# Six layer norms: statistics summed by a full matrix into all partitions

## The chip, the cores and the metric

One core of one Trainium2 chip. The time is device microseconds of one launch: median of three runs, 2749.5 us (2747.15 to 2751.34).

## The reference

Two encoder layers, each with three residual blocks that end in a layer norm, so six norms in all. T = 640 rows (512 of a prompt, 128 new frames of eight streams), D = 1024 features.

```
def layer_norm(x, g, b):
    xf = x.astype(jnp.float32)
    mu = jnp.mean(xf, axis=-1, keepdims=True)
    var = jnp.mean(jnp.square(xf - mu), axis=-1, keepdims=True)
    y = (xf - mu) * lax.rsqrt(var + LN_EPS) * g.astype(jnp.float32) + b.astype(jnp.float32)
...
def half_ffn_block(x, wg, wu, wd, g, b):
    return layer_norm(ALPHA * x + 0.5 * swiglu(x, wg, wu, wd), g, b)
...
for each layer:
    xp = half_ffn_block(xp, *ffn1)                        # norms 0 and 3
    yp, kp, vp = mixer(xp, ...)                           # attention, with input and output projections
    xp = layer_norm(ALPHA * xp + yp, ...)                 # norms 1 and 4
    xp = half_ffn_block(xp, *ffn2)                        # norms 2 and 5
```

The sample rows xs go through the same blocks beside the prompt rows xp.

## The kernel before, in words

The kernel is written engine by engine: each has its own instruction list, in the order in which it is written out, and waits on semaphores where it needs another's result. There is no planner; the order in the code is the order of the work.

The residual stream `xres` lies transposed in on-chip memory: 128 partitions by KD = 8 tiles by 640 rows, so that the features run over partitions and tiles. A mean over features is thus a sum over 8 tiles and 128 partitions. Every product takes operands split into a high and a low part: ScalarE writes the high part of a weight (`split_high`, `high`, L849 and L888), the low part is a subtraction by POOL (`split_low`, L708) or VectorE (`low`, L1204). A feed-forward block (`ffn`) computes its operands in a ring of RING = 7 buffers, numbered q; its first operand tiles q = 0 to 6 are prepared while the block before ends. Some are made from sums of weight quarters (`sums`, L1194 to L1199, four VectorE operations).

The last step of each block runs over the eight feature tiles d. In a feed-forward block TensorE computes one tile (L1706, 3.5 us); VectorE adds it to the residual (L1282), adds the tile to `zsum` (L1289) and its square, which ScalarE makes (L948), to `qsum` (L1292). In an output projection (`down`) units s = 0, 1 of a loop over i take the place of d, with lines L1626, L1159, L1164, L859 and L1167. `clear_sums` sets both sums to zero ahead of that (L1170, L1171). The last z is not added to `zsum`.

Then comes the norm. TensorE (`statistics`) turns `zsum`, then the last z, then `qsum` into a mean and a mean square per row: for each of TT = 5 groups of 128 rows a matmul with the sum as stationary operand and a column `ones` of 1/D as moving operand (L1745); the result is 128 x 5, rows over partitions. VectorE copies the mean (L1308), squares it (L1310), subtracts (var, L1317); ScalarE takes the root (L972, which loads a table first); VectorE takes the reciprocal (L1319). As the tiles need mean and 1/std along the free dimension in all partitions, VectorE puts each on diagonals of 128 x 128 blocks (L1302), and TensorE multiplies that by a matrix of ones (L1759, 512 + 128 columns), which spreads it over all partitions into PSUM, `spread_ps`. From there VectorE centres each tile k (L1328) and scales it (L1335) into one of two buffers `sq`; ScalarE applies g and b, once as the high part of the next operand (L978, L980) and once as the new `xres` (L981). The first product of the next block waits for the first high part.

In norms 1, 2 and 4 (`split`) a feed-forward block follows: VectorE's low parts q = 0 to 2 stand ahead of the last residual sum, q = 3 to 6 inside `norm`; ScalarE's high parts q = 0 to 2 are done by the last tile but one and q = 3 to 6 behind the last square. Norms 0 and 3 lead to an input projection, whose weights POOL splits meanwhile. Norm 5 is the last one: TensorE transposes each finished tile (L1979), ScalarE copies it out (L990) and SP stores it.

Of the kernel before, what the change touches and what calls it, by code (L numbers as in the profile page):

```python
# [22 lines left out]
def hybrid_encoder_step(nc, io):  # L23
# [62 lines left out]
    STEP = 8  # L86
    LOADS = 2 + (4 + KH) * (SETS - 1) + KH
# [42 lines left out]
    with ExitStack() as ctx:  # L130
# [17 lines left out]
        ones = sb("ones", [P, 1])  # L148
# [10 lines left out]
        diag = big[:, 2:4, :]  # L159
# [27 lines left out]
        mean, mean2, var, std, rstd = (sb(n, [P, TT]) for n in ("mean", "mean2", "var", "std", "rstd"))  # L187
# [71 lines left out]
        mean_copied = sem("mean_copied")  # L259
# [4 lines left out]
        diag_done = sem("diag_done")  # L264
        spread = sem("spread")
# [427 lines left out]
        def _(pool):  # L693
# [5 lines left out]
            nc.gpsimd.memset(ones[:], 1.0 / D).then_inc(s_const, 1)  # L699
            nc.gpsimd.memset(eps[:], EPS).then_inc(s_const, 1)  # L700
            nc.gpsimd.memset(one[:], 1.0).then_inc(s_const, 1)
            pool.wait_ge(s_const, 4)
# [142 lines left out]
        def _(act):  # L845
# [5 lines left out]
            def down_step(n, i, kt_next, norm):  # L851
                for s in range(2):
                    split_high(s, n + 1, kt_next)
                    square_of(n, i, s, norm)

            def square_of(n, i, s, norm):
                act.wait_ge(out_taken[s], n + 2)
                act.wait_ge(qsum_done, i * 2 + (norm * (KD + 1) + 1))
                nc.scalar.activation(sq[:, s, :], row(xres, i * 2 + s), ACT.Square).then_inc(sq_done, 1)  # L859

            def down(base, norm, f):
                with act.Fori(0, DOWN - 1) as i:
                    down_step(i + base, i, KD, norm)
                high(f, 0)
                square_of(base + DOWN - 1, DOWN - 1, 0, norm)
                high(f, 1)
                high(f, 2)
                square_of(base + DOWN - 1, DOWN - 1, 1, norm)
                for q in range(3, RING):
                    high(f, q)  # L870
# [27 lines left out]
            def ffn(f, finish):  # L898
# [39 lines left out]
                def down_step(g, d):  # L938
# [4 lines left out]
                    if g == SETS - 1:  # L943
                        L = NORM_OF[f]
                        act.wait_ge(f_dn, KD * (SETS * f + g) + d + 1)
                        act.wait_ge(h_lo, DP * (f + 1))
                        act.wait_ge(qsum_done, L * (KD + 1) + max(d, 1))
                        nc.scalar.activation(sq[:, d % 2, :], xres[:, d, :], ACT.Square).then_inc(sq_done, 1)  # L948
                        finish(d)
# [10 lines left out]
            def to_ffn(f):  # L960
                def finish(d):
                    if d == KD - 3:
                        for q in range(3):
                            high(f, q)
                    if d == KD - 1:
                        for q in range(3, RING):
# [174 lines left out]
        def _(dve):  # L1141
# [11 lines left out]
            def down_step(n, i, first, norm, final=False, between=None):  # L1153
                for s in range(2):
                    if s and between:
                        between()
                    z = row(xres, i * 2 + s)
                    dve.wait_ge(mm_done[s], n + 2)
                    nc.vector.scalar_tensor_tensor(out=two(z), in0=two(z), scalar=ALPHA if first else 1.0,  # L1159
                                                   in1=out2(s), op0=ALU.mult, op1=ALU.add).then_inc(out_taken[s], 1)  # L1160
                    if not (final and s == 1):
                        dve.wait_ge(out_taken[s], n + 2)
                        dve.wait_ge(zsum_done, i * 2 + (norm * KD + s + 1))
                        nc.vector.tensor_tensor(zsum, zsum, z, ALU.add).then_inc(zsum_done, 1)  # L1164
                    dve.wait_ge(sq_done, i * 2 + (norm * KD + s + 1))
                    dve.wait_ge(qsum_done, i * 2 + (norm * (KD + 1) + s + 1))
                    nc.vector.tensor_tensor(qsum, qsum, sq[:, s, :], ALU.add).then_inc(qsum_done, 1)  # L1167

            def clear_sums():
                nc.vector.memset(zsum, 0.0).then_inc(zsum_done, 1)  # L1170
                nc.vector.memset(qsum, 0.0).then_inc(qsum_done, 1)  # L1171

            def down(base, first, norm, f):
                clear_sums()
                with dve.Fori(0, DOWN - 1) as i:
                    down_step(i + base, i, first, norm)
                sums(f, 0, 0)

                def between():
                    sums(f, 1, 0)  # L1180
                    for q in range(3):
                        low(f, q)
                down_step(base + DOWN - 1, DOWN - 1, first, norm, final=True, between=between)
# [38 lines left out]
            def ffn(f, base):  # L1222
# [52 lines left out]
                def down_step(g, d):  # L1275
# [3 lines left out]
                    if g == SETS - 1 and d == 0:  # L1279
                        clear_sums()  # L1280
# [4 lines left out]
                    if g == SETS - 1:  # L1285
                        if d < KD - 1:
                            dve.wait_ge(f_dn, n + 1)
                            dve.wait_ge(zsum_done, L * KD + d + 1)
                            nc.vector.tensor_tensor(zsum, zsum, z, ALU.add).then_inc(zsum_done, 1)  # L1289
                        dve.wait_ge(sq_done, L * KD + d + 1)  # L1290
                        dve.wait_ge(qsum_done, L * (KD + 1) + d + 1)
                        nc.vector.tensor_tensor(qsum, qsum, sq[:, d % 2, :], ALU.add).then_inc(qsum_done, 1)  # L1292
                        if f == 1 and d in (3, 4):
                            sums(f + 1, d - 3, 0)
                        if f == 1 and d == KD - 2:
                            for q in range(3):
                                low(f + 1, q)
# [3 lines left out]
            def on_diagonals(i, stat):  # L1301
                nc.vector.tensor_tensor(diag[:, i, :].rearrange("p (j n) -> p j n", n=P),  # L1302
                                        ident[:].unsqueeze(1).to_broadcast([P, TT, P]),
                                        stat[:].unsqueeze(2).to_broadcast([P, TT, P]), ALU.mult).then_inc(diag_done, 1)

            def norm(L, last=False, split=None):
                dve.wait_ge(mean_done, L + 1)
                nc.vector.tensor_copy(mean[:], ps[:, 6, 0:TT]).then_inc(mean_copied, 1)  # L1308
                dve.wait_ge(mean_copied, L + 1)
                nc.vector.tensor_tensor(mean2[:], mean[:], mean[:], ALU.mult).then_inc(m2_done, 1)  # L1310
                on_diagonals(0, mean)
                if split:
# [697 lines left out]
```

## Time and profile before

| | |
|---|---|
| median of three runs | 2749.5 us |
| the profiled execution's own time | 2754.45 us |
| its span | 2752.7 us |
| TensorE busy | 2586.0 us, 94% of the span |
| VectorE busy | 1745.7 us, 63% |
| ScalarE busy | 1184.1 us, 43% |
| POOL busy | 359.7 us, 13% |

The page gives for each engine the time in which it had an instruction running. Such shares are means over stages with different limits. What one place costs is read from its timeline: which instruction starts when, and what it waited for. The granted clock (PEclk) is TensorE's: 1.00 is 2.4 GHz, 0.50 is 1.2 GHz, and a number between them is a mean over a stretch with both.

### The profile page before, as it was taken

What the parts mean: (1) busy time and instruction counts of PE and PEld (TensorE: products, weight loads), DVE (VectorE), ACT (ScalarE), POOL (GpSimd) and SP (SyncE); (2) the same over time, 40 slices, a digit from 0 to 9 for tenths busy, and PEclk for the clock granted to TensorE, in tenths of its full rate; (3) what the DMA queues carried; (4) which work ended last, traced back from release to release, by engine and by line L of the source; (5) the groups of instructions that cost most, each with busy time, mean ns of one, the idle gap of its engine ahead of it and who ended that gap; (6) DMA issues with size and microseconds to landing.
All of it is one profiled execution on the core that took longest, in us unless ns stands there. A gap on an engine that the chain in (4) does not pass through costs nothing.

```text
span 2752.7 us, 47292 instructions
## 1 busy us (share of the span) xinstructions
PE 2586.0 (94%) x17816; PEld 2423.4 (88%) x17816; DVE 1745.7 (63%) x3061; ACT 1184.1 (43%) x2273; POOL 359.7 (13%) x406
## 2 busy tenths in 40 slices
PE   6999999998888899999989999999987998999998
PEld 6999998997557799999979999987874697999997
DVE  6766667112656876666787666673855577766666
ACT  5444444323542554444465444443254525444444
POOL 4000000433312200000010000012246221000000
PEclk9999999999999899999989999999999998999998
DMA  2323322233393122222213222222130621222222
GB/s 93 107 96 111 106 82 62 71 113 110 114 314 129 58 81 85 77 90 80 77 31 97 73 85 85 82 57 49 51 93 13 152 61 62 93 62 77 85 77 62
DMA packets 260480, 241.05 MB, mean 88 GB/s; under 512 B 13777, under 2 KB 235201, under 8 KB 260289
## 3 DMA queue, kind: packets, MB, share of 16 engines
q1 hardware_dynamic: 260288, 238.47, 28.1%
q8 instruction: 123, 2.02, 0.3%
q14 instruction: 69, 0.56, 0.1%
HBM read 223.46 MB, written 14.98 MB: 87 GB/s over the span
## 4 chain that ended last, share of the span: by engine, by line
PE 81%; issue 5%; DVE 4%; ACT 4%; POOL 3%; DMA 2%; SPq 0%; DVEq 0%; POOLq 0%; ACTq 0%
PE ps L1695 37%; PE ps L1706 21%; PE ps L1626 12%; PE ps L1636 1%; PE ps L1795 1%; DMA raw<-in_ffn_w_up 1%; PE ps L1808 1%; PE ps L1785 1%; PE ps L1852 1%; POOL xbl L731 1%; PE ps L1838 1%; PE ps L1868 1%; PE ps L1759 1%; PE ps L1889 1%; ACT wh L888 1%
## 5 line engine op out<-in xcount | busy, mean ns | idle before, releaser
L1695 PE MATMUL ps<-xbh,wh 128*128 128x320 f32 x1392 | 432.5, 311 | 21.5 <-issue 21.5
L1695 PE MATMUL ps<-xbl,wh 128*128 128x320 f32 x1392 | 431.8, 310 | 0.0
L1695 PE MATMUL ps<-xbh,wl 128*128 128x320 f32 x1392 | 431.2, 310 | 0.0
L1695 PE MATMUL ps<-xbl,whx 128*128 128x320 f32 x1008 | 311.7, 309 | 0.0
L1695 PE MATMUL ps<-xbh,whx 128*128 128x320 f32 x1008 | 311.6, 309 | 0.0
L1695 PE MATMUL ps<-xbh,wlx 128*128 128x320 f32 x1008 | 311.5, 309 | 0.0
L1282 DVE SCALAR_TENSOR_TENSOR xres<-xres,ps 128x640 f32<-128x640 f32 x192 | 157.5, 820 | 233.6 <-PE ps L1706 233.6
L708 POOL TENSOR_TENSOR wl<-raw,wh 128x1024 fp32r<-128x1024 f32 x56 | 141.1, 2521 | 1162.2 <-ACT wh L849 1162.2
L1695 PEld LDWEIGHTS ps<-xbh,wh 128*128 128x128 f32 x1392 | 264.5, 190 | 22.5 <-issue 22.5
L1695 PEld LDWEIGHTS ps<-xbl,wh 128*128 128x128 f32 x1392 | 264.3, 190 | 0.0
L1695 PEld LDWEIGHTS ps<-xbh,wl 128*128 128x128 f32 x1392 | 264.1, 190 | 0.0
L888 ACT ACTIVATE wh<-s_buf 128x512 fp32r<-128x512 f32 x224 | 140.5, 627 | 171.5 <-PE ps L1706 139.7
L888 ACT ACTIVATE whx<-raw 128x512 fp32r<-128x512 f32 (+1 forms) x228 | 139.3, 613 | 165.4 <-PE ps L1706 86.3
L1204 DVE TENSOR_TENSOR wl<-raw,wh 128x512 fp32r<-128x512 f32 (+1 forms) x228 | 153.6, 674 | 86.8 <-ACT wh L888 76.1
L888 ACT ACTIVATE wh<-raw 128x512 fp32r<-128x512 f32 (+1 forms) x228 | 139.6, 614 | 149.7 <-PE ps L1706 101.9
L1204 DVE TENSOR_TENSOR wlx<-raw,whx 128x512 fp32r<-128x512 f32 (+1 forms) x228 | 154.1, 679 | 75.5 <-ACT whx L888 74.2
L1706 PE MATMUL ps<-hh,wh 128*128 128x320 f32 x800 | 183.8, 310 | 13.1 <-DVE xres L1282 7.4
L1695 PEld LDWEIGHTS ps<-xbh,wlx 128*128 128x128 f32 x1008 | 189.6, 188 | 0.0
L1695 PEld LDWEIGHTS ps<-xbl,whx 128*128 128x128 f32 x1008 | 189.2, 188 | 0.0
L1695 PEld LDWEIGHTS ps<-xbh,whx 128*128 128x128 f32 x1008 | 189.2, 188 | 0.0
L1626 PE MATMUL ps<-xh,wh 128*128 128x320 f32 x800 | 183.0, 310 | 2.5 <-POOL wl L708 2.0
L1706 PE MATMUL ps<-hl,wh 128*128 128x320 f32 x800 | 183.0, 309 | 0.0
(296 smaller groups left out, 5616.3 us busy)
## 6 DMA issues: line engine op xcount, KB each, us to landing
raw<-in_ffn_w_gate SPq DMA_DIRECT2D x44, 1024.0 KB, 5.4
raw<-in_ffn_w_up SPq DMA_DIRECT2D x44, 1024.0 KB, 5.4
raw<-in_ffn_w_down SPq DMA_DIRECT2D x80, 512.0 KB, 3.5
a_kc<-in_cache_a_k SPq DMA_DIRECT2D x16, 1024.0 KB, 5.4
a_vc<-in_cache_a_v SPq DMA_DIRECT2D x16, 1024.0 KB, 5.2
raw<-in_a_w_in SPq DMA_DIRECT2D x24, 512.0 KB, 3.8
raw<-in_b_w_in SPq DMA_DIRECT2D x16, 512.0 KB, 3.8
skewed<-tab SPq DMA_DIRECT2D x16, 328.0 KB, 6.0
```

The source lines that it names most:

```text
L708: nc.gpsimd.tensor_tensor(wl[s][:, 0:kt, :], raw[s][:, 0:kt, :], wh[s][:, 0:kt, :].bitcast(F32), ALU.subtract).then_inc(w_lo[s], 1)
L731: nc.gpsimd.tensor_tensor(x_block(xbl, k), x_res(k), x_block(xbh, k).bitcast(F32), ALU.subtract).then_inc(xl_ready, 1)
L888: nc.scalar.activation(high_of(q)[:, 0:tiles_of(q), :], weights_of(q), ACT.Copy).then_inc(f_hi, 1)
L1204: nc.vector.tensor_tensor(low_of(q)[:, 0:k, :], weights_of(q), high_of(q)[:, 0:k, :].bitcast(F32), ALU.subtract).then_inc(f_lo, 1)
L1282: nc.vector.scalar_tensor_tensor(out=two(z), in0=two(z), scalar=ALPHA if g == 0 else 1.0, in1=ps[:, b:b + 2, 0:TH], op0=ALU.mult, op1=ALU. ...
L1626: mm = nc.tensor.matmul(ps[:, 2 * s + c, 0:TH], w[:, k, :], x[:, k, TH * c:TH * (c + 1)], start=k == 0 and j == 0, stop=k == kt - 1 and j ...
L1636: mm = nc.tensor.matmul(ps[:, 2 * s + c, 0:TH], w[:, k, :], x[:, k, TH * c:TH * (c + 1)], start=k == 0 and w is wh[s] and x is xh, stop=la ...
L1695: mm = nc.tensor.matmul(ps[:, bank, 0:TH], w[:, k, :], xb[:, x, k, :], start=starts and k == 0 and i == 0, stop=k == KH - 1 and i == 2, sk ...
L1706: mm = nc.tensor.matmul(ps[:, b + c, 0:TH], w[:, k, :], x[:, k, TH * c:TH * (c + 1)], start=k == 0 and i == 0, stop=k == tiles - 1 and i == 2)
L1759: mm = nc.tensor.matmul(spread_ps[i][:, lo:hi], one[:], diag[:, i, lo:hi], start=True, stop=True)
L1785: nc.tensor.matmul(ps[:, 2 * (u % 2) + r, 0:P * (qt + 1)], mix["qT"][rows, t, P * qt:P * (qt + 1)], keys, start=True, stop=True).then_inc( ...
L1795: mm = nc.tensor.transpose(ps[:, 4 + r, P * k:P * (k + 1)], prob_buf(m, u, r)[:, P * k:P * (k + 1)], ident[:])
```

## The change

The column `ones` goes; the matrix `one` holds 1/D. TensorE multiplies `one` by the sums themselves, 640 columns wide, so that mean and mean square come out in all partitions at once: first `zsum`, then `qsum` (both now without the last tile), then the last z, then the last square straight from `sq`. The diagonals and spreading matmuls go. ScalarE squares the spread mean (`m2`), VectorE subtracts it from the spread mean square, ScalarE takes the root and VectorE the reciprocal, each of these now 128 x 640; the reciprocal is written over the mean square in PSUM. VectorE centres three tiles between these steps, and then centres tile k + 3 ahead of scaling tile k.

The sums are no longer cleared: the first addition adds tiles 0 and 1 (`add_stats`). The loop of `down` is written out. The high and low parts q = 0 to 6 of the next feed-forward block move: low parts 0 to 4 come ahead of the last residual sum and 5, 6 first in `norm`; the high parts stand one or two behind each square from d = 3 on; the sums of weight quarters behind norm 2 move from d = 3, 4 to d = 1, 2.

```
-            nc.gpsimd.memset(one[:], 1.0).then_inc(s_const, 1)
+            nc.gpsimd.memset(one[:], 1.0 / D).then_inc(s_const, 1)
...
@@ ScalarE
+            def square_of(n, d, norm):
+                act.wait_ge(out_taken[d % 2], n + 2)
+                if d >= 2:
+                    act.wait_ge(qsum_done, NSUM * norm + max(d - 2, 1))
+                nc.scalar.activation(sq[:, d % 2, :], xres[:, d, :], ACT.Square).then_inc(sq_done, 1)
...
+                        if i < DOWN - 1:
+                            split_high(s, base + i + 1, KD)
+                        elif s == 0:
+                            high(f, 0)
+                        else:
+                            for q in range(1, 5):
+                                high(f, q)
+                        square_of(base + i, d, norm)
+                for q in range(5, RING):
                     high(f, q)
...
             def to_ffn(f):
                 def finish(d):
-                    if d == KD - 3:
-                        for q in range(3):
-                            high(f, q)
-                    if d == KD - 1:
-                        for q in range(3, RING):
-                            high(f, q)
+                    for q in {3: (0,), 4: (1,), 5: (2,), 6: (3, 4), 7: (5, 6)}.get(d, ()):
+                        high(f, q)
...
             def norm(L, last=False, split=False):
+                act.wait_ge(mean_done, L + 1)
+                nc.scalar.activation(m2, spread_ps[0], ACT.Square).then_inc(m2_done, 1)
                 act.wait_ge(var_done, L + 1)
-                nc.scalar.activation(std[:], var[:], ACT.Sqrt, bias=eps[:, 0:1]).then_inc(std_done, 1)
+                nc.scalar.activation(std, var, ACT.Sqrt, bias=eps[:, 0:1]).then_inc(std_done, 1)
...
@@ VectorE
+            def add_stats(L, d, taken, count):
+                if d < KD - 1:
+                    dve.wait_ge(taken, count)
+                    if d:
+                        if d > 1:
+                            dve.wait_ge(zsum_done, NSUM * L + d - 1)
+                        nc.vector.tensor_tensor(zsum, xres[:, 0, :] if d == 1 else zsum, xres[:, d, :],
+                                                ALU.add).then_inc(zsum_done, 1)
+                        dve.wait_ge(sq_done, L * KD + d + 1)
+                        if d > 1:
+                            dve.wait_ge(qsum_done, NSUM * L + d - 1)
+                        nc.vector.tensor_tensor(qsum, sq[:, 0, :] if d == 1 else qsum, sq[:, d % 2, :],
+                                                ALU.add).then_inc(qsum_done, 1)
...
+                        if i == DOWN - 1:
+                            sums(f, s, 0)
+                            if s:
+                                for q in range(5):
+                                    low(f, q)
...
-                        if f == 1 and d in (3, 4):
-                            sums(f + 1, d - 3, 0)
-                        if f == 1 and d == KD - 2:
-                            for q in range(3):
+                        add_stats(L, d, f_dn, n + 1)
+                        if f == 1 and d in (1, 2):
+                            sums(f + 1, d - 1, 0)
+                        if f == 1:
+                            for q in {4: (0,), 5: (1, 2), 6: (3, 4)}.get(d, ()):
                                 low(f + 1, q)
...
             def norm(L, last=False, split=None):
+                def centre(k):
+                    nc.vector.tensor_tensor(xres[:, k, :], xres[:, k, :], spread_ps[0], ALU.subtract).then_inc(centred, 1)
                 if split:
                     low(split, 5)
                     low(split, 6)
+                dve.wait_ge(m2_done, L + 1)
+                centre(0)
+                dve.wait_ge(msq_done, L + 1)
+                nc.vector.tensor_tensor(var, spread_ps[1], m2, ALU.subtract).then_inc(var_done, 1)
+                for k in range(1, 3):
+                    centre(k)
+                dve.wait_ge(std_done, L + 1)
+                nc.vector.reciprocal(spread_ps[1], std).then_inc(rstd_done, 1)
+                dve.wait_ge(rstd_done, L + 1)
+                for k in range(KD):
+                    if k + 3 < KD:
+                        centre(k + 3)
+                    dve.wait_ge(centred, L * KD + k + 1)
+                    if k >= 2:
+                        dve.wait_ge(x_ready, (L + 1) * KD + k - 1)
+                    nc.vector.tensor_tensor(sq[:, k % 2, :], xres[:, k, :], spread_ps[1], ALU.mult).then_inc(scaled, 1)
...
@@ TensorE
+                def sums(i, of, first):
+                    for lo, hi in ((0, 512), (512, T)):
+                        mm = nc.tensor.matmul(spread_ps[i][:, lo:hi], one[:], of[:, lo:hi], start=first, stop=not first)
                     return mm
+                pe.wait_ge(zsum_done, NSUM * (L + 1))
+                sums(0, zsum, True)
+                pe.wait_ge(qsum_done, NSUM * (L + 1))
+                sums(1, qsum, True)
                 pe.wait_ge(taken, count)
+                sums(0, xres[:, KD - 1, :], False).then_inc(mean_done, 1)
+                pe.wait_ge(sq_done, KD * (L + 1))
+                sums(1, sq[:, 1, :], False).then_inc(msq_done, 1)
```

## Rows read from the trace of the kernel before

**Rows 1.** The profile's chain that ended last: shares of the span by engine

```profile
PE 81%; issue 5%; DVE 4%; ACT 4%; POOL 3%; DMA 2%; SPq 0%; DVEq 0%; POOLq 0%; ACTq 0%
```

**Rows 2.** Stretches: A:B us, busy (instructions) PE PEld DVE ACT POOL, PEclk, DMA, GB/s

```profile
440.00:466.50 26.50, 25.07 (x171) 24.81 (x170) 20.26 (x25) 7.25 (x10) 0.34 (x1) 1.00 0.15 41
...
466.50:480.00 13.50, 9.15 (x46) 6.60 (x44) 9.97 (x14) 4.93 (x7) 4.37 (x2) 0.75 0.27 78
...
2725.30:2735.70 10.40, 7.65 (x42) 5.47 (x40) 7.11 (x13) 3.24 (x4) 0.00 (x0) 0.75 0.00 0
```

**Rows 3.** Timeline, norm 0: start us, us, engine, line, operation, out<-in, shape, [idle before]

```profile
465.15 0.82 DVE L1292 TENSOR_TENSOR big<-big 128x640 f32<-128x640 f32 x1
...
466.80 1.17 PE L1745 MATMUL ps<-ones,big 128*128 128x1 f32 x10
...
467.00 0.82 DVE L1282 SCALAR_TENSOR_TENSOR xres<-xres,ps 128x640 f32<-128x640 f32 x1 [1.02 <-PE ps L1706]
...
469.68 3.00 DVE L1302 TENSOR_TENSOR big<-ident,mean 128x640 f32<-128x640 f32 x1
...
472.74 4.63 PE L1759 MATMUL ps<-big,one 128*128 128x512 f32 x8 [1.91 <-DVE big L1302]
...
477.48 0.82 DVE L1335 TENSOR_TENSOR big<-xres,ps 128x640 f32<-128x640 f32 x1 [0.65 <-PE ps L1759]
```

**Rows 4.** Timeline, norm 5

```profile
2725.68 0.82 DVE L1282 SCALAR_TENSOR_TENSOR xres<-xres,ps 128x640 f32<-128x640 f32 x1 [1.02 <-PE ps L1706]
...
2729.37 1.47 PE L1759 MATMUL ps<-big,one 128*128 128x512 f32 x4
...
2731.11 1.55 DVE L1328 TENSOR_TENSOR xres<-xres,ps 128x640 f32<-128x640 f32 x2
...
2731.25 2.50 PE L1759 MATMUL ps<-big,one 128*128 128x512 f32 x4 [0.41 <-DVE big L1302]
...
2733.86 0.82 DVE L1335 TENSOR_TENSOR big<-xres,ps 128x640 f32<-128x640 f32 x1 [1.20 <-PE ps L1759]
```

**Rows 5.** Timeline, norm 1

```profile
915.81 1.89 DVE L1204 TENSOR_TENSOR wlx<-raw,whx 128x512 fp32r<-128x512 f32 x3
...
917.81 0.82 DVE L1159 SCALAR_TENSOR_TENSOR xres<-xres,ps 128x640 f32<-128x640 f32 x1
...
921.50 1.28 ACT L972 ACT_TABLE_LOAD   x1
...
922.79 0.30 ACT L972 ACTIVATE std<-var,eps 128x5 f32<-128x5 f32 x1
...
926.84 0.82 DVE L1335 TENSOR_TENSOR big<-xres,ps 128x640 f32<-128x640 f32 x1
```

**Rows 6.** Timeline, norm 2

```profile
1378.20 1.89 DVE L1204 TENSOR_TENSOR wlx<-raw,whx 128x512 fp32r<-128x512 f32 x3
...
1380.01 0.81 DVE L1282 SCALAR_TENSOR_TENSOR xres<-xres,ps 128x640 f32<-128x640 f32 x1
...
1389.33 0.82 DVE L1335 TENSOR_TENSOR big<-xres,ps 128x640 f32<-128x640 f32 x1
```

**Rows 7.** Instructions of a line, narrow VectorE operations: duration ns min/median/max, first and last start

```profile
L1319 DVE RECIPROCAL rstd<-std x6: 190/190/192, 473.1 to 2730.1; 128x5 f32<-128x5 f32 x6
...
L1391 DVE RECIPROCAL at_inv<-at_sum x64: 158/160/166, 669.6 to 2119.9; 128x2 f32<-128x2 f32 x64
...
L1450 DVE RECIPROCAL rinv<-rsum x32: 164/164/165, 758.2 to 2195.2; 128x1 f32<-128x1 f32 x32
...
L1317 DVE TENSOR_TENSOR var<-ps,mean x6: 151/159/165, 472.6 to 2729.6; 128x5 f32<-128x5 f32 x6
```

**Rows 8.** Instructions of a line, full-width operations

```profile
L1328 DVE TENSOR_TENSOR xres<-xres,ps x48: 814/814/822, 475.3 to 2741.9; 128x640 f32<-128x640 f32 x48
...
L981 ACT ACTIVATE xres<-big,b_t,g_t x48: 901/908/920, 479.2 to 2745.9; 128x640 f32<-128x640 f32 x48
...
L990 ACT ACTIVATE nat<-ps x8: 704/705/707, 2737.1 to 2749.0; 128x640 f32<-128x640 f32 x8
```

More of the change, by code:

```diff
@@ L86, in hybrid_encoder_step @@
     STEP = 8
+    NSUM = KD - 2
     LOADS = 2 + (4 + KH) * (SETS - 1) + KH
@@ L158, in hybrid_encoder_step @@
         zsum, qsum = big[:, 0, :], big[:, 1, :]
-        diag = big[:, 2:4, :]
+        m2, var = big[:, 2, :], big[:, 3, :]
+        std = m2
         sq = big[:, 6:8, :]
@@ L849, in split_high @@
                 nc.scalar.activation(wh[s][:, 0:kt, :], raw[s][:, 0:kt, :], ACT.Copy).then_inc(w_hi[s], 1)
[L851 to L859, printed above, removed]
-            def down(base, norm, f):
[L862 to L868, printed above, removed]
-                for q in range(3, RING):
+            def square_of(n, d, norm):
[3 more added lines that the diff above has]
+                nc.scalar.activation(sq[:, d % 2, :], xres[:, d, :], ACT.Square).then_inc(sq_done, 1)
+            def down(base, norm, f):
+                for i in range(DOWN):
+                    for s in range(2):
+                        d = 2 * i + s
+                        if i < DOWN - 1:
[7 more added lines that the diff above has]
+                for q in range(5, RING):
                     high(f, q)
@@ L1151, in slopes @@
                 nc.vector.tensor_copy(nslope_s[:], ps[:, 5, 0:2]).then_inc(s_const, 1)
[L1153 to L1180, printed above, removed]
-                    for q in range(3):
-                        low(f, q)
-                down_step(base + DOWN - 1, DOWN - 1, first, norm, final=True, between=between)
+            def add_stats(L, d, taken, count):
[11 more added lines that the diff above has]
+                                                ALU.add).then_inc(qsum_done, 1)
@@ new lines, in down @@
+            def down(base, norm, f):
+                for i in range(DOWN):
+                    for s in range(2):
+                        d, z = 2 * i + s, xres[:, 2 * i + s, :]
+                        if i == DOWN - 1:
[3 more added lines that the diff above has]
+                                    low(f, q)
+                        dve.wait_ge(mm_done[s], base + i + 2)
+                        nc.vector.scalar_tensor_tensor(out=two(z), in0=two(z), scalar=ALPHA, in1=out2(s),
+                                                       op0=ALU.mult, op1=ALU.add).then_inc(out_taken[s], 1)
+                        add_stats(norm, d, out_taken[s], base + i + 2)
@@ L1595, in _ @@
             attention(0)
-            down(a_out, True, 1, 1)
+            down(a_out, 1, 1)
             norm(1, split=1)
@@ L1610, in _ @@
             attention(1)
-            down(b_out, True, 4, 3)
+            down(b_out, 4, 3)
             norm(4, split=3)
```

73 lines of the change are left out of this document (5 added, 68 removed).

## The prediction

> **What bounds the kernel now.** I read three views. First the chain that ended last: TensorE holds 81% of it and VectorE 4% [rows 1]; the matrix engine is the bound of the long stages, so a change around them counts only where TensorE stands still. Then the stretches before and after each norm: ahead of norm 0 TensorE is busy 25.07 of 26.50 us at granted clock 1.00, in the norm's own 13.50 us only 9.15 at a mean of 0.75 [rows 2]. The norms are those places: nothing of the next stage can start before the normalised x. Last, the timeline of each norm. The reader is to see one serial chain: the last residual sum (s, its start), 1-column matmuls, the small VectorE operations, a diagonal, a spread, the second diagonal, the second spread, and then the first scaled tile, which releases everything behind. I measure from s to the start of that tile: norm 0 takes 477.48 - 467.00 = 10.48 us [rows 3], norm 5 8.18 [rows 4], norm 1 9.03 [rows 5], norm 2 9.32 [rows 6]; norm 3 repeats norm 0 and norm 4 repeats norm 1. From the scaled tile on, the work is the same in both kernels (two VectorE operations and two ScalarE ones per tile). So the change is worth the sum of six differences in this distance.
>
> **The change part by part**, in us from s.
>
> *TensorE.* Thirty 1-column matmuls and eight records of spreading go; four wide sums (zsum, qsum, the last z, the last square) come. A spread has the same shape (512 + 128 columns, two passes). One took 1.47 at the upper level (2.4 GHz) and 2.50 at the lower (1.2 GHz) [rows 4]; the level doubles only the streaming, so streaming is 1.03 and the tail 0.44. The old sum begins at -0.20 [rows 3], right behind the last product; zsum then streams to 0.83, qsum (last addition begun at 465.15, long done) to 1.86, the last z to 2.89, mean visible at 3.33; the last square to 3.92, mean square at 4.36. The last z waits behind qsum, not for VectorE (0.82). I take the upper level: the clock is 1.00 up to there [rows 2] and these matmuls leave no gap.
>
> *ScalarE.* It squares the mean out of PSUM: a 128x640 copy from PSUM takes 0.705 [rows 8], so 3.35 to 4.05. The table load of 1.28 then runs to 5.33, the wide square root behind it. Before, 5 columns took 0.30 [rows 5]; 640 cost between the plain copy's 0.705 and the scaled, biased 0.908 [rows 8]; I take 0.83. It starts when var is ready.
>
> *VectorE.* Full-width operations with a PSUM operand repeat every 0.74 (two took 1.55) [rows 4]. First tile centred 4.07, var 4.81 (ended 5.60), two more centred at 5.55 and 6.29. The root is done at 6.5, so it hides behind those; the reciprocal starts at 7.03.
>
> *The reciprocal* is the term that decides. The trace has none of 640 columns, so I bound it by the narrow ones: one column 164 ns, two 160, five 190, while a five-column subtraction takes 159 [rows 7]. Five to one gives 6.5 ns a column and 4.32 us for 640; five to two gives 10 and 6.54. Against the mean of the two (162 at 1.5 columns) the slope is 8.0, the base 150 ns, the price 5.27 us; I take that one, since it uses all three rows. The other end, for a rival, is that it streams like a full-width operation, 0.82 [rows 4]. With 0.03 for the self-wait, the next centring starts at 12.33 and the first scaled tile at 13.07.
>
> The Trainium skill (VectorE: DVE Perf Modes, "First, the fixed hardware budget") says the reciprocal is an iterative divide with a repeat count of 8. An estimate by that page, 8 cycles at its 0.96 GHz, is 5.33 us plus the base, 5.48, which would make my sum 1.3 us larger. No run here shows a wide one.
>
> *Norms 0 and 3:* 13.07 - 10.48 = +2.59 each. They lose the most on the old side, because the first diagonal took 3.00 us [rows 3] while POOL split weights; the subtractions that replace it have a PSUM operand, and that form keeps a median of 814 ns with a maximum of 822 although POOL works beside many of them [rows 8]. *Norm 5:* 13.07 - 8.18 = +4.89.
>
> *Norms 1 and 4:* five low parts instead of three stand in VectorE's order ahead of the last residual sum. Three took 1.89 [rows 5], so two more cost about 1.2, less the 0.11 that it waited anyway: it ends at 1.92. Behind the waiting sum stand the last z, its square and the norm; zsum and qsum run meanwhile, so the last z starts at 1.95, 0.09 later than TensorE could have taken it. Mean 3.42. ScalarE's square and two remaining high parts end at 3.7, squared mean 4.34, and the two low parts on VectorE end behind it: first tile centred 4.45, reciprocal 7.41, scaled tile 13.45. Difference +4.42 each.
>
> *Norm 2:* the old order put three low parts (1.89) in front of the last sum, while TensorE had ended [rows 6]. With the weight sums moved to d = 1, 2 and the low parts to d = 4, 5, 6, VectorE lags by some 2 us throughout (two sets of sums of 2.5 us against 3.5 us of products per d), and reaches the last sum at about -0.7. From there: mean 1.6, squared mean 2.5, first tile 2.6, reciprocal 5.55, scaled tile 11.59. Difference +2.27.
>
> *At nothing:* twelve clearing memsets and the first additions, which lie in VectorE's wait for products; the first diagonal's product; the unrolled down projection, whose products keep TensorE full; the moved high parts, whose buffers are free by then. If that cover were gone, a late low part would cost its 0.6 us once per FFN.
>
> **Sum:** 2 x 2.59 + 2 x 4.42 + 2.27 + 4.89 = +21.2 us. The profiled execution took 2754.45 us (its span 2752.7 and 1.75 around it), so 2775.6 for it; that execution lies 4.95 above the median of 2749.5, so I predict 2770.7, rounded 2771. The reciprocal's bounds alone put it between +15.5 and +28.8.
>
> A second rule speaks against the change. In the trace the root starts 0.01 us after the table load's 1.28 [rows 5]. The Trainium skill (ScalarE: Activation LUTs, "What ACT_TABLE_LOAD costs") adds a drain of about 1.38 to it. As it would delay the root past the two centrings, the sum would rise by about 2.8 us. The trace disagrees, so I leave it out.
>
> **Rivals.**
> *The reciprocal streams* (0.82 instead of 5.27): 6 x 4.45 us less, -5.5, so 2744.0. For it: a 190 ns operation shows little, and one and two columns differ the wrong way (164, 160). Against: five columns cost 30 ns more than two, where a subtraction of five columns costs nothing visible. The point from which it decides: the change gains if the reciprocal takes less than 5.27 - 21.2/6 = 1.74 us. This is the other side; the two serial diagonals and spreads would then be saved in norms 0, 2 and 3 only.
> *TensorE falls to its lower level during the sums.* Then each of the three sums up to the mean costs 1.03 more, 3.1 a norm: +39.8, so 2789. For it: in the old norm the mean clock is 0.75 and the second spread ran at the lower level [rows 2, 4]. Against: that fall followed 1-column matmuls and waits, and here there are neither until the mean square.
> *An intermediate price* of the reciprocal, 2 to 4 us: +1.6 to +13.6, so 2751 to 2763. Only a base that grows between two and five columns would give it.
> That the change does not do what it says I leave at zero: the order of the engines is written out.
>
> **How the numbers follow.** Forecast (8 ns a column) 0.75; streaming 0.16; lower level 0.04; intermediate 0.05. Range: the forecast's own 2765 to 2778, with 1 us a norm for the other terms, 2759 to 2784; I leave its low end at 2758. That leaves out streaming and the lower level, two in ten. 0.2% is 5.5 us, about what a measurement of this kernel can tell from no change. Slower: forecast, lower level and half of the intermediate, 0.81. Streaming ends just at the limit: 0.09 faster, 0.07 same; with the rest of the intermediate, same 0.10.
>
> **What would show it.** Six wide reciprocals near 5.3 us; from its own s to the first scaled tile 13.1 (norms 0, 3, 5), 12.4 (1, 4) and 12.3 (2), with s 1.1 later behind the last product than before in norms 1 and 4 and 0.7 earlier in norm 2; mean visible at 3.3 in norms 0, 3 and 5; four sums of 1.03 each at clock 1.00; the root ended before the third centring ends; diagonals gone and no 3.00 us operation in norms 0 and 3. The prediction is wrong if the reciprocal is under 1.8 us, or if the squared mean comes later than 5 us after s.

## The result, and the profile after

The changed kernel takes 2758.35 us (median of 9 runs, 2754.32 to 2759.80) against 2749.08 (9 runs beside it): a ratio of 1.0034, 95% interval 1.0023 to 1.0044, that is +9.3 us (+6.3 to +12.1). A second comparison of the same two kernels (experiment 5) gave 1.0043 (1.0030 to 1.0056), +11.8. So it is slower, as forecast, but by about half of the forecast +21.2. Three executions in a slower state, one of experiment 4 and two of experiment 5, stand in none of the comparisons.

The profiled execution took 2759.64 us (span 2757.9), 1.3 above its median; the one of before lay 5 above its own. The two spans therefore differ by 5.2 us only, and a difference of two traces has to be read stage by stage.

First the stretch that answers to the second of [rows 2], norm 0 of the changed kernel (A:B us, busy and instructions of PE, PEld, DVE, ACT, POOL, PEclk, DMA share, GB/s):

```profile
465.01:479.93 14.92, 5.39 (x22) 3.31 (x21) 11.16 (x11) 6.17 (x8) 4.38 (x2) 0.83 0.24 70
```

It is cut as before, from 0.5 us ahead of s to 2.52 behind the first scaled tile, and is 1.42 us longer. TensorE's work fell from 9.15 to 5.39 us; VectorE's rose from 9.97 to 11.16. TensorE was given less to do, and the stretch grew all the same.

The timeline of that norm, against [rows 3] (s, the last residual sum, is L1272, or L1173 behind an output projection; L1307 is the first scaled tile):

```profile
465.31 2.32 PE L1716 MATMUL ps<-big,one 128*128 128x512 f32 x8
465.51 0.82 DVE L1272 SCALAR_TENSOR_TENSOR xres<-xres,ps 128x640 f32<-128x640 f32 x1 [1.02 <-PE ps L1677]
...
467.47 1.25 PE L1716 MATMUL ps<-xres,one 128*128 128x512 f32 x4
...
468.75 0.70 ACT L965 ACTIVATE big<-ps 128x640 f32<-128x640 f32 x1 [0.66 <-PE ps L1716]
...
469.47 1.28 ACT L967 ACT_TABLE_LOAD   x1
469.56 0.82 DVE L1287 TENSOR_TENSOR xres<-xres,ps 128x640 f32<-128x640 f32 x1 [3.23 <-ACT big L965]
470.29 0.82 DVE L1295 TENSOR_TENSOR big<-ps,big 128x640 f32<-128x640 f32 x1
471.03 1.54 DVE L1287 TENSOR_TENSOR xres<-xres,ps 128x640 f32<-128x640 f32 x2
471.14 0.83 ACT L967 ACTIVATE big<-big,eps 128x640 f32<-128x640 f32 x1 [0.39 <-DVE big L1295]
472.49 4.15 DVE L1299 RECIPROCAL ps<-big 128x640 f32<-128x640 f32 x1
476.67 0.82 DVE L1287 TENSOR_TENSOR xres<-xres,ps 128x640 f32<-128x640 f32 x1
477.41 0.81 DVE L1307 TENSOR_TENSOR big<-xres,ps 128x640 f32<-128x640 f32 x1
```

Two diagonals, one of them the stretched operation of 3.00 us, and two spreads are gone. In their place stands one instruction, the reciprocal of 128 x 640; it ends last in the chain, the root having been done for 0.5 us when it starts. Line 1299 by itself (min/median/max ns) answers to the first row of [rows 7]:

```profile
L1299 DVE RECIPROCAL ps<-big x6: 4152/4156/4157, 472.5 to 2734.3; 128x640 f32<-128x640 f32 x6
```

22 times the narrow one, but 4.16 us and not 5.27. The other norms, against [rows 4 to 6]: norm 1, norm 2 and norm 5.

```profile
914.43 2.32 PE L1716 MATMUL ps<-big,one 128*128 128x512 f32 x8
...
915.54 0.81 DVE L1173 SCALAR_TENSOR_TENSOR xres<-xres,ps 128x640 f32<-128x640 f32 x1
...
926.73 0.82 DVE L1307 TENSOR_TENSOR big<-xres,ps 128x640 f32<-128x640 f32 x1
...
1376.10 2.32 PE L1716 MATMUL ps<-big,one 128*128 128x512 f32 x8
...
1377.16 0.82 DVE L1272 SCALAR_TENSOR_TENSOR xres<-xres,ps 128x640 f32<-128x640 f32 x1
...
1388.41 0.82 DVE L1307 TENSOR_TENSOR big<-xres,ps 128x640 f32<-128x640 f32 x1
...
2727.42 0.82 DVE L1272 SCALAR_TENSOR_TENSOR xres<-xres,ps 128x640 f32<-128x640 f32 x1 [1.02 <-PE ps L1677]
...
2739.26 0.82 DVE L1307 TENSOR_TENSOR big<-xres,ps 128x640 f32<-128x640 f32 x1
```

In norms 1 and 2 s now starts 1.1 us behind the first sum on TensorE, as low parts stand ahead of it in VectorE's order. The distances from s to the first scaled tile, in us:

| norm | 0 | 1 | 2 | 3 | 4 | 5 | sum |
|---|---|---|---|---|---|---|---|
| before | 10.48 | 9.03 | 9.32 | 10.48 | 9.03 | 8.18 | 56.52 |
| after | 11.90 | 11.19 | 11.25 | 11.84 | 11.25 | 11.84 | 69.27 |

The sum rose by 12.75. The study had two questions: is it the reciprocal that costs, and does all of such a sum reach the end, when the result was only 9.3?

### The profile page after: what moved, and what is told of

It reads as the page before. It is cut to its first block, busy times and chain, and to the rows that moved or that the text cites. A ratio compares the mean times of both kernels' runs of the same rounds, so it can differ in the third digit from the quotient of the medians.

```text
span 2757.9 us, 46865 instructions
## 1 busy us (share of the span) xinstructions
PE 2560.5 (93%) x17684; PEld 2402.5 (87%) x17684; DVE 1737.7 (63%) x3007; ACT 1190.0 (43%) x2279; POOL 357.1 (13%) x405
## 4 chain that ended last, share of the span: by engine, by line
PE 80%; DVE 6%; issue 5%; ACT 4%; POOL 3%; DMA 2%; SPq 0%; POOLq 0%; DVEq 0%; ACTq 0%
PE ps L1666 37%; PE ps L1677 21%; PE ps L1597 12%; PE ps L1607 2%; PE ps L1760 1%; PE ps L1773 1%; DMA raw<-in_ffn_w_up 1%; DVE ps L1299 1%; PE ps L1750 1%; PE ps L1803 1%; DVE xres L1287 1%; PE ps L1817 1%; POOL xbl L727 1%; ACT xres L976 1%; PE ps L1854 1%
## 5 line engine op out<-in xcount | busy, mean ns | idle before, releaser
L1666 PE MATMUL ps<-xbh,wh 128*128 128x320 f32 x1392 | 432.6, 311 | 18.1 <-issue 18.1
L1272 DVE SCALAR_TENSOR_TENSOR xres<-xres,ps 128x640 f32<-128x640 f32 x192 | 157.4, 820 | 241.1 <-PE ps L1677 241.1
L1677 PE MATMUL ps<-hh,wh 128*128 128x320 f32 x800 | 183.1, 310 | 12.8 <-DVE xres L1272 7.1
L1677 PE MATMUL ps<-hh,wl 128*128 128x320 f32 x800 | 182.2, 309 | 0.0
```

The lines of the kernel that those rows point to most:

```text
L1666: mm = nc.tensor.matmul(ps[:, bank, 0:TH], w[:, k, :], xb[:, x, k, :], start=starts and k == 0 and i == 0, stop=k == KH - 1 and i == 2, sk ...
L1677: mm = nc.tensor.matmul(ps[:, b + c, 0:TH], w[:, k, :], x[:, k, TH * c:TH * (c + 1)], start=k == 0 and i == 0, stop=k == tiles - 1 and i == 2)
```

## The experiments

Ratios are against the kernel before on the same chip, with 95% intervals; microseconds are (ratio - 1) x 2749.5. Theory A: a microsecond on a norm's chain is one at the end. Theory B: part of it is given back in the long stages behind norms 1, 2 and 4. Line numbers differ by a few from kernel to kernel.

**1. No division.**

```
- nc.vector.reciprocal(spread_ps[1], std)
+ nc.vector.tensor_scalar(spread_ps[1], std, 0.0, 0.5, ALU.mult, ALU.add)
```

> The changed kernel with the wide reciprocal replaced by one full-width operation that reads the root and writes 0.5 everywhere; the division is left out, nothing else. It should take between 0.4 and 0.82 us instead of 4.155, so each norm's distance from the last residual sum to the first scaled tile falls by 3.3 to 3.7 us, to 7.5 to 8.5. Theory A (each microsecond on a norm's chain reaches the end): -20 to -22.5 us against the changed kernel, some 11 to 13 us under the kernel before, about 2737. Theory B (in norms 1, 2 and 4 more than half of a change is given back, because TensorE then waits for a weight transfer that ends at about the same time): -14 to -16, some 5 to 7 us under the kernel before, about 2743. Streaming rival of the prediction: 2744.

Measured: 2741.03 us, 0.9968 (0.9956 to 0.9979), -8.8 us. Norm 0 of it:

```profile
465.80 0.82 DVE L1272 SCALAR_TENSOR_TENSOR xres<-xres,ps 128x640 f32<-128x640 f32 x1 [1.02 <-PE ps L1677]
...
472.77 0.82 DVE L1299 TENSOR_SCALAR ps<-big 128x640 f32<-128x640 f32 x1
...
474.37 0.81 DVE L1307 TENSOR_TENSOR big<-xres,ps 128x640 f32<-128x640 f32 x1
```

0.82 instead of 4.15 us, so 8.57 from s, and a sum of 49.25 over the six norms. With an operation that streams, the change would have been a gain: the price of the division decides its sign. The time lies between the two theories.

**2 and 3. A second, unused reciprocal**, in norms 0, 3 and 5, and in norms 1, 2 and 4.

```
+ if L in (0, 3, 5):     # the other run: (1, 2, 4)
+     nc.vector.reciprocal(var, std)
  nc.vector.reciprocal(spread_ps[1], std)
```

> The changed kernel with a second, unused wide reciprocal ahead of the first one in norms 0, 3 and 5, a delay of known size (4.15 us each, 12.5 in all). Nothing is left out. After norms 0 and 3 comes attention, after norm 5 the output. Both theories expect the whole of it: 12.5 us more than the changed kernel, 21 to 22 us over the kernel before, about 2771. If it is under 9 us, delays in these norms are given back too.

> The same delay of 3 x 4.15 = 12.5 us in norms 1, 2 and 4, behind which an FFN stands. Theory A: 12.5 us more than the changed kernel, about 2771, as in the run with norms 0, 3 and 5. Theory B: TensorE's wait for gate weights behind norm 1 (2.75 us left of 5.90) hides the first part of each delay, so 4 to 8 us more than the changed kernel, 2762 to 2766, and in the trace that wait is shorter or gone, while the norm itself is 4.15 us longer.

Measured: 2774.05 us, 1.0090 (1.0074 to 1.0105), +24.7; and 2774.63 us, 1.0093 (1.0077 to 1.0109), +25.6, both some 3 us over the 2771 expected. Norm 1 of the second:

```profile
916.11 0.81 DVE L1173 SCALAR_TENSOR_TENSOR xres<-xres,ps 128x640 f32<-128x640 f32 x1
...
922.37 4.14 DVE L1300 RECIPROCAL big<-big 128x640 f32<-128x640 f32 x1
926.43 4.10 DVE L1301 RECIPROCAL ps<-big 128x640 f32<-128x640 f32 x1
930.57 0.82 DVE L1287 TENSOR_TENSOR xres<-xres,ps 128x640 f32<-128x640 f32 x1
931.31 0.81 DVE L1309 TENSOR_TENSOR big<-xres,ps 128x640 f32<-128x640 f32 x1
```

15.20 us from s, 4.0 more than without. Both runs have the same sum, 81.3, and the same time. Theory B falls: it wanted 2762 to 2766 from the second. It also wanted TensorE's wait behind norm 1 shorter or gone. That wait, for which the profile names no releaser, reads (us in all, times, longest) in the changed kernel and in this one:

```profile
PE ps L1666 <- issue: 2.8, 1, 2.8
...
PE ps L1668 <- issue: 5.6, 1, 5.6
```

It is longer and not shorter (before, it read 5.9). A delay ahead of an FFN (a feed-forward block) is hidden no more than one ahead of attention.

**4. Logarithm and exponential on ScalarE** in place of root and reciprocal.

```
- nc.scalar.activation(std, var, ACT.Sqrt, bias=eps[:, 0:1])
+ nc.scalar.activation(std, var, ACT.Ln, bias=eps[:, 0:1])
+ nc.scalar.activation(spread_ps[1], std, ACT.Exp, scale=-0.5)
- nc.vector.reciprocal(spread_ps[1], std)
```

> The changed kernel with the root and the reciprocal replaced by two operations of ScalarE, a logarithm and then exp(-0.5 x), the second writing the spread reciprocal root; nothing is left out. The logarithm takes the place of the root (0.83), a second table load (1.28) and the exponential (0.83) that of the reciprocal (4.155): each norm shorter by 1.5 to 3 us, as VectorE's three centrings then hide part of it. Theory A: 9 to 18 us less than the changed kernel, from the level of the kernel before to 9 us under it. Theory B: 6 to 12 us less, so between 3 us over and 3 us under the kernel before. If the tables' later loads come more often, it gains less than either.

Measured: 2746.29 us, 0.9984 (0.9975 to 0.9994), -4.4 us: faster than either kernel. Norm 1 of it:

```profile
914.75 0.81 DVE L1175 SCALAR_TENSOR_TENSOR xres<-xres,ps 128x640 f32<-128x640 f32 x1
...
919.67 0.83 ACT L967 ACTIVATE big<-big,eps 128x640 f32<-128x640 f32 x1 [0.41 <-DVE big L1297]
920.52 1.28 ACT L969 ACT_TABLE_LOAD   x1
921.81 0.71 ACT L969 ACTIVATE ps<-big 128x640 f32<-128x640 f32 x1
922.55 0.82 DVE L1289 TENSOR_TENSOR xres<-xres,ps 128x640 f32<-128x640 f32 x1 [1.46 <-ACT ps L969]
923.29 0.81 DVE L1307 TENSOR_TENSOR big<-xres,ps 128x640 f32<-128x640 f32 x1
```

8.54 from s; the sum is 53.36, 3.2 under that of before. A table load (1.28) and the exponential (0.71) stand in the place of the reciprocal's 4.155 us.

**5 and 6. Both kernels unchanged, once more.**

> The changed kernel itself once more, beside the kernel before on one chip. If the time is the sum of what changed between the last residual sum and the first scaled tile (+12.75 us over the six norms in the first trace), it comes out 10 to 14 us over the kernel before. If something outside the norms gives 3 to 4 us back, it stays at 8 to 10.

> The kernel before itself, for a second trace. If the stages between the norms last as long in both kernels, their sum in this trace, corrected for its own distance from the median, equals that of the changed kernel's traces (2689 to 2693 us) within 2 us; in the first trace of before it was 2696.2, at 5 us over the median.

Measured: the changed kernel 1.0043 (1.0030 to 1.0056), +11.8; the kernel before against itself 1.0003 (0.9993 to 1.0013). The second trace of before was taken of an execution of 2747.47 us (span 2745.7); its distances sum to 56.33, within 0.2 of the first. All the rest of its span is 2745.7 - 56.33 = 2689.4 us, where the first trace of before had 2752.7 - 56.52 = 2696.2 and the changed kernel has 2757.9 - 69.27 = 2688.6. So most of the 7 us by which the long stages looked shorter in the changed kernel belong to one execution of the kernel before. Not all of it is settled: the second trace lies 1.7 us under its kernel's median of 2749.12, the changed kernel's 1.3 over its own, and with both set to their medians 2691.0 stands against 2687.3. These 3.7 us are more than the 2 that I had allowed; they are the gap between +12.75 and +9.3 once more (by the second comparison, +11.8, it is 1 us).

**7. The old norm in the new surroundings.** The order of low and high parts, the additions and the unrolled projection are those of the changed kernel; the norm is the old one, with the last square as a fourth group of 1-column sums.

```
- sums(0, zsum, True); sums(1, qsum, True)                    # full matrix, wide
- sums(0, xres[:, KD - 1, :], False); sums(1, sq[:, 1, :], False)
+ sums(6, zsum, True, False); sums(7, qsum, True, False)      # 1-column
+ sums(6, xres[:, KD - 1, :], False, True); sums(7, sq[:, 1, :], False, True)
+ two diagonals, two spreads, narrow root and reciprocal as before
```

> The changed kernel's surroundings (order of the low and high parts, sums without the last tile, unrolled projection) with the narrow norm of the kernel before: 1-column sums, now with the last square as a group of its own, two diagonals, two spreads, the narrow reciprocal. Nothing is left out. It tells the two halves of the change apart. Theory (the surroundings are worth only what they do to the last residual sum): distance from s to the first scaled tile as before, less the last addition of squares that VectorE no longer does, 0 to 0.8 us a norm, and 2 us at norm 2, whose s comes earlier: 2 to 7 us under the kernel before, 2742 to 2747. Rival (the surroundings give 3 to 4 us back in the long stages as well): 6 to 11 us under it. If the surroundings cost time, it is slower than before.

Measured: 2748.82 us, 0.9998 (0.9989 to 1.0007), -0.5 us, and a sum of distances of 57.45: a miss. I had let the last addition go at no price. Lines of norm 0, and of norm 5 the last ten matmuls:

```profile
468.34 1.25 PE L1729 MATMUL ps<-ones,xres 128*128 128x1 f32 x10
...
469.06 2.34 POOL L709 TENSOR_TENSOR wl<-raw,wh 128x1024 fp32r<-128x1024 f32 x1 [1.14 <-ACT wh L850]
...
469.70 0.16 DVE L1295 COPY mean<-ps 128x5 f32<-128x5 f32 x1 [2.49 <-PE ps L1729]
469.90 1.52 DVE L1297 TENSOR_TENSOR mean<-mean 128x5 f32<-128x5 f32 x1
471.34 0.81 DVE L1289 TENSOR_TENSOR big<-ident,mean 128x640 f32<-128x640 f32 x1
...
2723.05 2.24 PE L1729 MATMUL ps<-ones,big 128*128 128x1 f32 x10
```

Ten 1-column matmuls take as long (1.25) as four wide ones, so the squares ahead of the last z move the mean to 3.3 us from s. And the stretch by POOL did not go: it moved from the diagonal (3.00 before) to the 128 x 5 square of the mean, which took 1.52 us and ended with POOL's operation; in norm 5, where POOL is idle, it takes 0.17. In norm 0 the later mean and the shorter stretch all but cancel (10.55 us against 10.48). The sum is larger because of norm 5, 9.88 against 8.18: there TensorE is at its lower level from the last ten matmuls on (2.24 us for the same ten, granted clock 0.50), and both spreads run at it. The surroundings alone are worth -0.5 - 1.0 = -1.5 us beside their norms, with an interval of 2.5 either way: a hidden gain of 3 to 4 us lies at the edge of that, a larger one outside it.

**8. The reciprocal by width.**

```
+ if last:
+     for a, w in ((0, 320), (320, 160), (480, 64), (544, 16), (560, 5)):
+         nc.vector.reciprocal(var[:, a:a + w], std[:, a:a + w])
```

> The changed kernel with five more, unused reciprocals of 5, 16, 64, 160 and 320 columns in norm 5: the price of the reciprocal by its width, measured by itself. A straight line through the widest one (4.155 us at 640 columns over a base of 150 ns) has 6.26 ns a column and gives 0.18, 0.25, 0.55, 1.15 and 2.15 us. If the slope that I took from the narrow rows (8.0) held at narrow widths and fell later, they are 0.19, 0.28, 0.66, 1.43 and 2.71.

Measured, line 1301 as a whole (min/median/max ns: these are 5, 64 and 320 columns):

```profile
L1301 DVE RECIPROCAL big<-big x5: 132/495/2145, 2740.1 to 2743.7; 128x320 f32<-128x320 f32 x1, 128x160 f32<-128x160 f32 x1, 128x64 f32<-128x64 f32 x1, 128x16 f32<-128x16 f32 x1
```

and the two widths between, by form (busy us, ns of one):

```profile
L1301 DVE RECIPROCAL big<-big 128x160 f32<-128x160 f32 x1 | 1.1, 1095 | 0.0
...
L1301 DVE RECIPROCAL big<-big 128x16 f32<-128x16 f32 x1 | 0.2, 195 | 0.0
```

From 16 to 64 and from 64 to 160 columns it grows by 6.25 ns a column; the base is 95 ns back to back. From 160 to 320 it reads 6.56, but the one of 320 is the first of the five and stands behind a centring: it holds 50 ns over that line. The first theory's slope holds, with a base some 55 ns smaller where reciprocals follow each other; the slope that I read off the narrow rows, 8.0, is found at no width. The five columns of 190 ns in [rows 7], each behind a wait, take 132 ns in a row of equals: 58 ns of such a row is not work by column at all. The single execution took 2769.09 us.

**9. A hybrid**: the mean wide as in the changed kernel, the variance narrow, one diagonal, one spread; the root's table is loaded ahead of the squared mean. In words, in part:

```
+ sums(6, zsum, True, False); wide(0, oned, zsum, True, False); sums(7, qsum, True, False)
+ sums(6, last z); sums(7, last square); wide(0, oned, last z)
+ mean2 = ScalarE square of ps[:, 6, 0:5]; rstd = narrow reciprocal into PSUM
+ wide(1, one, diagonal of rstd)
```

> The half of the change that earns with the half of the kernel before that was cheap: the mean summed by a full matrix into all partitions, wide, and the variance by 1-column sums, squared mean on ScalarE out of PSUM, narrow root and reciprocal (the latter into PSUM), one diagonal and one spread; the table for the root loaded behind the last square. Nothing is left out. Worked out from rows: squared mean 3.2 us from s, table load to 4.5, root 4.8, reciprocal 5.1, diagonal 6.0, spread 7.5, first scaled tile 7.5 to 8.0, against 10.48, 9.03, 9.32, 10.48, 9.03 and 8.18 before. Theory A: 8 to 12 us under the kernel before, 2737 to 2741. Rival: TensorE stands between the sums and the spread and falls to its lower level, the spread takes 2.5 instead of 1.5, or the diagonal is stretched to 3 us by POOL in norms 0 and 3: first scaled tile at 9 to 10, 2746 to 2750.

Measured: 2755.40 us, 1.0017 (1.0006 to 1.0027), +4.7: slower, a clear miss. Norm 1 of it, where the first tile comes 10.19 us from s:

```profile
913.72 0.81 DVE L1182 SCALAR_TENSOR_TENSOR xres<-xres,ps 128x640 f32<-128x640 f32 x1
...
915.84 1.77 PE L1728 MATMUL ps<-ones,xres 128*128 128x1 f32 x10
...
917.47 2.27 PE L1728 MATMUL ps<-ones,big 128*128 128x1 f32 x10
...
919.61 2.48 PE L1733 MATMUL ps<-xres,oned 128*128 128x512 f32 x4
919.85 0.17 DVE L1301 TENSOR_TENSOR var<-ps,mean 128x5 f32<-128x5 f32 x1 [2.71 <-PE ps L1728]
```

Five groups of sums stand ahead of the mean square, 1.2 to 1.3 us each at the upper level, and put it at 6.1 us from s; the squared mean, expected at 3.2 us, begins at 4.0. Here TensorE also falls to its lower level amid the sums (1.77, then 2.27 for the same ten; granted clock 0.50 from the second of these on), the rival that I gave 0.04 for the changed kernel. The sum of the distances is 61.25, +4.8 against before, and the time +4.7.

**10 and 11. Logarithm and exponential again, and with VectorE's order changed.**

```
- centre(0); var; centre(1); centre(2); wait; for k: centre(k + 3); scale(k)
+ var; centre(0) ... centre(3);         wait; for k: scale(k); centre(k + 4)
```

> The kernel with logarithm and exponential in place of root and reciprocal once more, beside the hybrid on one chip. By its norms in the first trace (9.26, 8.54, 8.59, 9.19, 8.59 and 9.19 us from s to the first scaled tile, 3.2 less than before in all) it lies 2 to 6 us under the kernel before, 2743 to 2747.

> The kernel with logarithm and exponential, with VectorE's order in the norm changed as its trace suggests: the variance ahead of the first centring, four centrings (instead of three) ahead of the wait for the reciprocal root, where VectorE stood for 1.46 us, and each further centring behind the scaling instead of ahead of it. Nothing is left out. From the rows of its trace: variance 0.4 us earlier, and the first scaled tile 0.74 us less behind the exponential, so 8.1 us from s in norms 0, 3 and 5 and 7.4 in 1, 2 and 4. If the time goes with the sum of these distances: 46.5 us against 56.4 before, 9 to 12 us under the kernel before, 2737 to 2741. Rival: ScalarE, which spends 1.8 us on each tile, is the limit from there on, and the earlier start is lost again: 2744 to 2746.

Measured: 2745.91 us, 0.9985 (0.9977 to 0.9994), -4.1; and 2738.73 us, 0.9959 (0.9944 to 0.9975), -11.3 us. Norm 0 of the latter:

```profile
466.84 0.82 DVE L1274 SCALAR_TENSOR_TENSOR xres<-xres,ps 128x640 f32<-128x640 f32 x1 [1.02 <-PE ps L1676]
...
472.00 3.01 DVE L1289 TENSOR_TENSOR xres<-xres,ps 128x640 f32<-128x640 f32 x4
...
474.26 0.71 ACT L969 ACTIVATE ps<-big 128x640 f32<-128x640 f32 x1
475.00 0.82 DVE L1304 TENSOR_TENSOR big<-xres,ps 128x640 f32<-128x640 f32 x1
```

8.16 us from s; four centrings now fill the wait exactly, and the tile follows the exponential at once. The sum is 46.9, 9.6 under before, and the earlier start was kept to the end: the rival (ScalarE as the limit) fell. This is the best version found.

**All together**, against the sum of distances of before (56.4, mean of its two traces):

| kernel | sum | change of the sum | measured | interval |
|---|---|---|---|---|
| changed | 69.3 | +12.8 | +9.3, +11.8 | 6.3 to 12.1, 8.2 to 15.4 |
| 1 no division | 49.3 | -7.2 | -8.8 | -12.1 to -5.8 |
| 2 twice in 0, 3, 5 | 81.3 | +24.9 | +24.7 | 20.3 to 28.9 |
| 3 twice in 1, 2, 4 | 81.3 | +24.9 | +25.6 | 21.2 to 30.0 |
| 4, 10 log and exp | 53.4 | -3.1 | -4.4, -4.1 | -6.9 to -1.6, -6.3 to -1.6 |
| 7 old norm | 57.5 | +1.0 | -0.5 | -3.0 to +1.9 |
| 9 hybrid | 61.3 | +4.8 | +4.7 | 1.6 to 7.4 |
| 11 order | 46.9 | -9.6 | -11.3 | -15.4 to -6.9 |

In every kernel the time follows that one sum, on average about 1 us below it; the change of the sum lies in the measured interval in nine of the ten comparisons, all but the changed kernel's first. Theory A stands.

## Why the prediction was right in sign and wrong in size

**The method was right.** The prediction was the sum of six distances, and that sum is what moved.

**The step that failed is the reciprocal's price**: "Against the mean of the two (162 at 1.5 columns) the slope is 8.0, the base 150 ns, the price 5.27 us; I take that one". It is 4.155 us, under even the lower bound of 4.32: 6 x (5.27 - 4.155) = 6.7 us too much, more than half of the 9.4 to 11.9 us by which the forecast change missed. The three rows of [rows 7] span 30 ns, and one column is slower than two there, so a few ns of a row are not its columns. Between the slope taken (8.0) and the one measured (6.26) lie 6 ns over the 3.5 columns from which I read it. Experiment 8 shows the line that was behind them: over 95 ns and 6.25 a column the rows of one, two and five columns hold 63, 52 and 64 ns more. It is the row of two that bent the slope upward; one to five, with about the same excess at both ends, gave 6.5, close to the truth.

The 2758.35 us lie inside the range of 2758 to 2784, by 0.35. That is luck: the price was outside the bounds on which the range was built, and the part of the gap that the price does not explain stays open, as told below.

The Trainium skill (VectorE: DVE Perf Modes, "First, the fixed hardware budget") gives the repeat count of 8 from which I had estimated 5.48 us. The measured 6.25 ns are 6 cycles of the 0.96 GHz used there, so the measurement decides against that estimate.

**With 4.155 in its place the sum is +14.5.** From the traces it is +13.5, taken as the prediction took it, from the first sum on TensorE: 12.75 for the six distances, +0.9 each in norms 1 and 4, whose s waits for two more low parts (0.20 to 1.11 us behind that sum; forecast 1.1 later), and -1.0 in norm 2 (2.09 to 1.06; forecast 0.7 earlier). By norm, from s:

| norm | forecast with 4.155 | measured |
|---|---|---|
| 0, 3 | +1.48 each | +1.42, +1.36 |
| 1, 4 | +2.20 each | +2.16, +2.22 |
| 2 | +1.87 | +1.93 |
| 5 | +3.78 | +3.66 |

**Step by step, norm 0:** the squared mean was forecast to begin at 3.35 us from s and began at 3.24; centring 4.07 against 4.05; variance 4.81, 4.78; reciprocal 7.03, 6.98. The root took 0.827 us for 0.83, the table load 1.28. The root ended 0.5 us before the reciprocal could start. No operation of 3.00 us is left. So the order of the chain and the streaming terms held, and one duration did not.

The Trainium skill (ScalarE: Activation LUTs, "What ACT_TABLE_LOAD costs") wants a drain of 1.38 us with a load. In experiment 4 the exponential starts 0.01 us after its load ended, on the path, and that load 0.02 us after the logarithm, so leaving the drain out was right.

**The rivals.** The streaming reciprocal did not happen, but its time was tested: 2744 forecast, 2741.03 in experiment 1. The point from which the change gains was put at 1.74 us. By the traces, with 4.155 standing for +12.75, it is 4.155 - 12.75/6 = 2.03; the price measured is twice that. The intermediate price (2 to 4 us, 2751 to 2763), with 0.05, came nearest to what happened, in its time, in its price (4.155) and in its condition: the base does differ from row to row. TensorE's lower level did not fall into the sums: the granted clock is 1.00 over them in all six norms, and no record of them is stretched (min/median/max ns of 512 and 128 columns together):

```profile
L1716 PE MATMUL ps<-big,one x72: 272/434/595, 465.3 to 2731.4; 128*128 128x512 f32 x36, 128*128 128x128 f32 x36
...
L1716 PE MATMUL ps<-xres,one x24: 272/434/595, 467.5 to 2730.4; 128*128 128x512 f32 x12, 128*128 128x128 f32 x12
```

**What stays open:** the changed kernel's own two comparisons give +9.3 and +11.8, where the traces say +12.75 to +13.5. Of the 9.4 to 11.9 us by which the forecast missed, the reciprocal's price is 6.7 and the other terms 1.0; 1.7 to 4.2 us have no cause that a run shows. The average over the table leaves about 1 us in the long stages, which all these kernels share; experiment 7 bounds what the surroundings give at -1.5 within 2.5 either way. One wait is a candidate: the one without a releaser, shown above for norm 1. Over the four FFNs it sums to 21.5 and 20.1 us in the two traces of before and to 18.1 in the changed kernel's. But it also reads 22.6 and 21.3 in two traces of one kernel (experiments 4 and 10) and 16.6 in experiment 1, so no run shows that the change moved it.

## What to carry to other kernels

Where a change rests on an operation that the trace shows only in another width, the narrow rows bound its base and not its slope: 6 ns of unexplained difference became 1.1 us in each norm, and so the range has to be built on the slope's uncertainty, with the break-even price (here 2 us) named beside it. On a serial chain between two full stages, sum the chain's length over all its occurrences: ten comparisons with sums from -10 to +25 us came out within 3.5 us of it. Widening a narrow statistic was cheap in the sums, squares and subtractions here (0.7 to 1.25 us each) and dear in the reciprocal (4.155). The wide form paid when two operations and a table load on ScalarE took the reciprocal's place (-4 us), and more when VectorE's order filled the wait (-11).

## What the runs showed of the hardware beyond this

- Reciprocal on VectorE: 6.25 ns a column from 16 to 160 columns over 95 ns. At 640 columns it takes 4.155 us into PSUM and 4.14 into SBUF behind a centring, and 4.10 into PSUM right behind another reciprocal.
- Matmuls of a 128 x 128 fp32 stationary with one moving column are no cheaper as a sum than wide ones: 1.25 us for the ten that 640 values need, 1.25 for four wide records of 512 and 128 columns, both at the upper level.
- Even a VectorE operation of 128 x 5 with two SBUF inputs was stretched to the end of POOL's: 1.52 and 1.58 us in norms 0 and 3 against 0.17 in the others (experiment 7). With an operand in PSUM none was stretched: the changed kernel's 48 centrings take 810 to 822 ns, and about a third of them run beside a POOL operation.
- Executions of one kernel scatter with the granted clock: of the kernel before, beside the experiments, those with a mean clock of 0.970 took 2746 to 2748 us, those with 0.965 to 0.966 2751 to 2757, and those between lie in either group. The profiled execution of before lay 5 us over its median, and its second trace shows that none of that was in the norms.
